# Constant products at the ends of two linear attentions, a first gathering in halves, and three pieces of work moved ahead

**Profile.** How to read it: one execution, slowest core, us unless ns; L and a number is a source line. 1 busy time by engine, 2 the same in 40 slices (tenths; PEclk the granted TensorE clock), 3 DMA queues, 4 the chain that set the end, 5 groups by cost and what they waited for, 6 DMA issues and landing times. The chain is left out here.

```text
span 2372.3 us, 37468 instructions
## 1 busy us (share of the span) xinstructions
PE 2240.7 (94%) x12335; PEld 1840.1 (78%) x12335; DVE 1847.1 (78%) x2016; ACT 1538.7 (65%) x2044; POOL 45.8 (2%) x56
## 2 busy tenths in 40 slices
PE   7989889998998999999988899999999999999997
PEld 6778567776776899987757688888888888888886
DVE  4655689997757556566667699999999999999996
ACT  4554489996643544456443587777777777777785
POOL 0000000000003000000003000000000000000000
PEclk9999999999998999999998899999999999999999
DMA  8534199997630465556500599999999999999992
GB/s 291 164 112 137 51 364 371 367 370 257 193 105 2 140 188 184 185 176 174 166 1 24 205 360 351 362 347 361 348 356 352 358 351 354 361 347 374 334 374 93
DMA packets 280618, 593.73 MB, mean 250 GB/s; under 512 B 26273, under 2 KB 39489, under 8 KB 280385
## 3 DMA queue, kind: packets, MB, share of 16 engines
q1 hardware_dynamic: 280512, 592.33, 70.3%
HBM read 591.21 MB, written 1.05 MB: 250 GB/s over the span
## 5 line engine op out<-in xcount | busy, mean ns | idle before, releaser
L418 DVE TENSOR_TENSOR ring_lo<-ring,ring_hi 128x1024 fp32r<-128x1024 f32 (+1 forms) x1120 | 1337.7, 1216 | 274.8 <-ACT ring_hi L413 213.7
L413 ACT ACTIVATE ring_hi<-ring 128x1024 fp32r<-128x1024 f32 (+1 forms) x1120 | 1162.8, 1056 | 408.8 <-PE psum L436 387.2
L434 PE MATMUL psum<-ring_hi,xg_hi 128*128 128x512 f32 x896 | 355.3, 397 | 5.9 <-PEq L191 3.5
L436 PE MATMUL psum<-ring_hi,xg_lo 128*128 128x512 f32 x896 | 350.5, 391 | 0.0
L435 PE MATMUL psum<-ring_lo,xg_hi 128*128 128x512 f32 x896 | 349.7, 390 | 0.0
L434 PE MATMUL psum<-ring_hi,xT_hi 128*128 128x512 f32 (+2 forms) x512 | 201.9, 394 | 17.0 <-DVE ring_lo L418 10.7
L434 PEld LDWEIGHTS psum<-ring_hi,xg_hi 128*128 128x128 f32 x896 | 169.0, 189 | 39.8 <-issue 3.7
L436 PE MATMUL psum<-ring_hi,xT_lo 128*128 128x512 f32 (+2 forms) x512 | 198.1, 387 | 0.0
L435 PE MATMUL psum<-ring_lo,xT_hi 128*128 128x512 f32 (+2 forms) x512 | 198.1, 387 | 0.0
L436 PEld LDWEIGHTS psum<-ring_hi,xg_lo 128*128 128x128 f32 x896 | 168.7, 188 | 36.0
L435 PEld LDWEIGHTS psum<-ring_lo,xg_hi 128*128 128x128 f32 x896 | 169.1, 189 | 33.6
(11 more groups left out here) (549 smaller groups left out, 3219.2 us busy)
## 6 DMA issues: line engine op xcount, KB each, us to landing
ring<-in_moe_w_gate_dram SPq DMA_DIRECT2D x224, 512.0 KB, 5.3
ring<-in_moe_w_up_dram SPq DMA_DIRECT2D x224, 512.0 KB, 5.5
ring<-in_moe_w_down_dram SPq DMA_DIRECT2D x224, 512.0 KB, 4.9
ring<-in_w_in_dram SPq DMA_DIRECT2D x76, 512.0 KB, 4.9
ring<-in_w_gate_dram SPq DMA_DIRECT2D x64, 512.0 KB, 5.5
ring<-in_w_up_dram SPq DMA_DIRECT2D x64, 512.0 KB, 5.2
ring<-in_w_down_dram SPq DMA_DIRECT2D x64, 512.0 KB, 5.3
ring<-in_ffn_w_gate_dram SPq DMA_DIRECT2D x28, 512.0 KB, 3.9
```

Source lines behind the costliest of these rows:

```text
L413: sc.activation(raw_view(ring_hi, FINE, num, a, width), raw_view(ring, RAW, num, a, width), ACT.Copy) \
L418: v.tensor_tensor(raw_view(ring_lo, FINE, num, a, width), raw_view(ring, RAW, num, a, width), raw_view(ring_hi, FINE, num, a, width).bitca ...
L434: pe.matmul(out_, lhsT[0], rhs[0], start=start, stop=False)
L436: return pe.matmul(out_, lhsT[1], rhs[0], start=False, stop=stop)
```

**Timings so far.**

| | before |
|---|---|
| median of three runs | 2382.86 us |
| profiled execution | 2374.43 us, span 2372.3 us |
| granted clock, mean | 0.977 |
| TensorE busy | 2240.7 us (94%) |
| VectorE busy | 1847.1 us (78%) |
| ScalarE busy | 1538.7 us (65%) |
| granted clock 776 to 778 us | 0.50 |
| granted clock 1322 to 1324 us | 0.50 |
| granted clock 1332 to 1334 us | 0.50 |

**Reference program.**

```
# first block
z = rms_norm(x, g_mix) @ w_in
q, k, v, su, sv, ga, gb = split(z)
y_sgu = spatial_gating(gelu(su), gelu(sv), w_s, b_s, ...) @ w_sgu_out
# second block, layers i = 0, 1
lb_p = softmax(hgrn_lb_logits, axis=0)
lower_bounds = cumsum(lb_p, axis=0) - lb_p[0]        # 0 for layer 0
u = rms_norm_2(h, norm_attn[i]) @ w_in[i]
o_c = gla_mixer(...)                                  # chunked gated linear attention
f = lb + (1 - lb) * sigmoid(z);  o_d = hgrn2 with log f, (1 - lb) * sigmoid(-z)
h = h + concat(o_a, o_b, o_c, o_d) @ w_out[i]
h = h + (swiglu(c) if i == 0 else moe_swiglu(c, top 2 of 8 experts))
```

**Modification.** Constant products are added: nine before the last unit's crossing, nine before the last couple's values, four at the end of each linear attention; four before and nine after the first gathering, and eight instead of five after the token counts of the second mixture. The gathering is evicted in two halves. The lower bounds of layer 1 are computed beside the input product of that layer. In the first block one weight piece is split beside the transposes, and the spatial mixing comes earlier among the pieces of the input product.

```diff
-    def take_early():
-        got = [p for p in to_take[:ws.AHEAD] if isinstance(p, Piece)]
+    def take_early(most=ws.AHEAD):
+        got = [p for p in to_take[:most] if isinstance(p, Piece)]
...
-    def transposes(jobs, width, dst, scale=None, most=None):
+    def transposes(jobs, width, dst, scale=None, most=None, early=()):
...
             def _(e):                       # vector; scalar has make_his
+                make_los(e, early)
...
-                       flat(dst), scale=gain[:], most=most)
+                       flat(dst), scale=gain[:], most=most, early=take_early(1) if most else ())
...
                     @block.tensor           # first_gather
+                        keep_busy(7, 4)
                         e.wait_ge(d.sem, d.at(1))
-                        g.inc(gather_rows(xn, disp))
+                        for c in range(2):
+                            g.inc(gather_rows(xn, disp, range(4 * c, 4 * c + 4)))
+                        keep_busy(7, 9)
...                                          # vector and scalar evict each half (ks)
+                            l.inc(v.tensor_tensor(xg_lo[:, ks, :], gathered_psum[:, ks, :], xg_hi[:, ks, :].bitcast(F32), ALU.subtract))
+                            h.inc(sc.activation(xg_hi[:, ks, :], gathered_psum[:, ks, :], ACT.Copy))
...
                 def vector_beside(e):       # input product of the hybrid layer
+                    if layer:
+                        step(v.tensor_tensor(ex_sum[:], hg_logits[:, 0, :], hg_logits[:, 1, :], ALU.max))
+                        step(v.tensor_tensor(ex[:], hg_logits[:], row_bc(ex_sum[:], [LAYERS]), ALU.subtract), lb_ready)
...
+                    if layer:
+                        e.wait_ge(lb_exp.sem, lb_exp.at(1))
+                        step(v.tensor_tensor(ex_sum[:], ex[:, 0, :], ex[:, 1, :], ALU.add))
+                        step(v.reciprocal(ex_sum[:], ex_sum[:]))
+                        step(v.tensor_tensor(lb[:], ex[:, 1, :], ex_sum[:], ALU.mult))
+                        step(v.tensor_scalar(top[:], lb[:], -1.0, 1.0, ALU.mult, ALU.add))
...                                          # the same operations leave the stage ahead of the linear attentions
                     def crossing(n):
-                        e.wait_ge(decayed.sem, decayed.at(n + 1))
                         e.wait_ge(exped.sem, exped.at(min(n + 2, len(units))))
+                        if n == len(units) - 1:
+                            e.wait_ge(cross_ok.sem, cross_ok.at((n - 1) // 2))
+                            keep_busy(4, 9)
+                        e.wait_ge(decayed.sem, decayed.at(n + 1))
...
                     def attended(m):
+                        if m == len(couples) - 1:
+                            e.wait_ge(cross_ok.sem, cross_ok.at(couples[m][0] // 2 + 1))
+                            keep_busy(4, 9)
                         e.wait_ge(sums.sem, sums.at(m + 1))
...
                     for m in (len(couples) - 2, len(couples) - 1):
                         attended(m)
+                    keep_busy(4, 4)
...
-                    keep_busy(7, 13 if stacked else 5)
+                    keep_busy(7, 13 if stacked else 8)
...
-                    yield from idle(7)      # tensor_beside, before the spatial mixing
+                    yield from idle(4)
...
-                    yield from idle(8)      # vector_beside
+                    yield from idle(3)
```

More of the change, by code:

```diff
@@ L530, in _ @@
             def _(e):
+                make_his(e, early)
                 for g, group in enumerate(groups):
@@ L1095, in take_group, with gather_rows @@
         return group
-    def gather_rows(xn, dispatch):
-        for k in range(KT):
+    def gather_rows(xn, dispatch, ks=range(KT)):
+        for k in ks:
             for h in range(HALVES):
@@ L1165, in _ @@
                         d.inc(make_dispatch(disp, 0))
-                        e.wait_ge(h.sem, h.at(1))
-                        l.inc(v.tensor_tensor(xg_lo[:], gathered_psum, xg_hi[:].bitcast(F32), ALU.subtract))
+                        for c in range(2):
+                            ks = slice(4 * c, 4 * c + 4)
+                            e.wait_ge(h.sem, h.at(c + 1))
+                            l.inc(v.tensor_tensor(xg_lo[:, ks, :], gathered_psum[:, ks, :], xg_hi[:, ks, :].bitcast(F32), ALU.subtract))
                     @block.scalar
                     def _(e):
-                        e.wait_ge(g.sem, g.at(1))
-                        h.inc(sc.activation(xg_hi[:], gathered_psum, ACT.Copy))
+                        for c in range(2):
+                            ks = slice(4 * c, 4 * c + 4)
+                            e.wait_ge(g.sem, g.at(c + 1))
+                            h.inc(sc.activation(xg_hi[:, ks, :], gathered_psum[:, ks, :], ACT.Copy))
             def tensor(e):
@@ L2003, in hybrid_mixers @@
         lam = tmp(L2, "lam", [P, 2])
+        if layer:
+            lb, top = (hg_logits[:, n, :] for n in range(2))
         lam_init = 0.8 - 0.6 * math.exp(-0.3 * layer)
@@ L2059, in hybrid_mixers @@
                     sums2, root2 = tmp(prep, "ss_final", [P, HALVES]), tmp(prep, "root_final", [P, HALVES])
+                if layer:
+                    ex, ex_sum = tmp(prep, "lb_exp", [P, LAYERS, MH * HD]), tmp(prep, "lb_sum", [P, MH * HD])
+                lb_ready, lb_exp = S("bounds_max_ready"), S("bounds_exp")
                 xss, xrt, rinv = (tmp(prep, n, [P, HALVES]) for n in ("ss", "rms", "rinv"))
@@ L2151, in vector_beside @@
                     step(v.tensor_scalar(lam[:, 0:1], lam[:, 0:1], -lam_init, None, ALU.add))
-                    yield from idle(2)
+                    yield
+                    if layer:
+                        e.wait_ge(lb_exp.sem, lb_exp.at(1))
[3 more added lines that the diff above has]
+                        step(v.tensor_scalar(top[:], lb[:], -1.0, 1.0, ALU.mult, ALU.add))
+                    yield
                     for i, (s_, q) in enumerate(((ss_w, sq_w), (ss_t, sq_t[:]))):
@@ L2223, in scalar_beside @@
                     exp_ready.inc(sc.activation(dots[:], dots[:], ACT.Exp))
+                    if layer:
+                        e.wait_ge(lb_ready.sem, lb_ready.at(1))
+                        lb_exp.inc(sc.activation(ex[:], ex[:], ACT.Exp))
                     yield from idle(2)
@@ L2482, in hybrid_mixers @@
             ab, mn = (tmp(short, n, [P, HALVES, MH * GLA_DK]) for n in ("gabs", "gmin"))
-            lb, top = (tmp(short, n, [P, MH * HD]) for n in ("lower_bound", "lb_max"))
-            ex = tmp(short, "lb_exp", [P, LAYERS, MH * HD])
             sg = tmp(short, "sigmoid", [P, HALVES, MH * HD])
@@ L2487, in hybrid_mixers @@
                 "transposed", "rank_copied", "keys_ready", "router_ready", "gate_abs", "gate_log"))
-            sig, one_more, soft, sg_ok, lb_ready, lb_exp, f_ready, flog_ready, copied, zeroed = (S(n) for n in (
-                "gates_ready", "gates_plus_one", "gates_log", "sigmoid_ready", "bounds_max_ready", "bounds_exp", "forget_ready",
+            sig, one_more, soft, sg_ok, f_ready, flog_ready, copied, zeroed = (S(n) for n in (
+                "gates_ready", "gates_plus_one", "gates_log", "sigmoid_ready", "forget_ready",
                 "forget_log", "bank_copied_act", "zeros_written"))
@@ L2514, in _ @@
                     step = make_step(e)
-                    if layer:
-                        step(v.tensor_tensor(top[:], hg_logits[:, 0, :], hg_logits[:, 1, :], ALU.max))
-                        step(v.tensor_tensor(ex[:], hg_logits[:], row_bc(top[:], [LAYERS]), ALU.subtract), lb_ready)
                     e.wait_ge(turned_ok.sem, turned_ok.at(1))
@@ L2529, in _ @@
                     step(v.tensor_scalar(mn[:], lg[:], 0.0, 1.0 / GLA_TAU, ALU.min, ALU.mult))
[L2530 to L2535, removed]
                     e.wait_ge(log_ready.sem, log_ready.at(1))
@@ L2557, in _ @@
                     sig.inc(sc.activation(k1, uc("rf"), ACT.Exp, scale=-1.0))
-                    if layer:
-                        e.wait_ge(lb_ready.sem, lb_ready.at(1))
-                        lb_exp.inc(sc.activation(ex[:], ex[:], ACT.Exp))
                     e.wait_ge(turned_ok.sem, turned_ok.at(2))
@@ L2660, in crossing @@
                     def crossing(n):
+                        e.wait_ge(exped.sem, exped.at(min(n + 2, len(units))))
+                        if n == len(units) - 1:
+                            e.wait_ge(cross_ok.sem, cross_ok.at((n - 1) // 2))
+                            keep_busy(4, 9)
                         e.wait_ge(decayed.sem, decayed.at(n + 1))
-                        e.wait_ge(exped.sem, exped.at(min(n + 2, len(units))))
                         for k, m in enumerate(of_unit[n]):
```

**Estimate beforehand.** TensorE was taken to set the pace everywhere the change touches, by its clock or by waits for VectorE and GpSimd chains. Terms 7.6 + 3 + 1.5 + 4 = 16 us, taken as 15: 2368 us, range 2359 to 2377.

**After the run.** The kernel needs nearly the same time, 0.49% less.

The changed kernel takes 2367.49 us (median of seven runs, 2359.8 to 2369.78) against 2376.75 us for the kernel before (seven runs, 2374.64 to 2383.15). The ratio is 0.9951, with an interval of 0.9939 to 0.9963: 11.6 us less (8.8 to 14.5). The two medians by themselves differ by 9.3 us, which lies in that interval.

What follows compares the result with a forecast made beforehand.

Steps and rivals of the forecast that it cites:

- Linear attentions: Ends of both linear attentions: constant products fill the waits and hold the clock; about 3.8 us per layer, 7.6 for two.
- the full fall of 13.7 us: End of layer 0's linear attention: granted clock goes from 1.00 to 0.50 and stays until about 779.5 us, 13.7 in all.
- Bounds of layer 1: Lower bounds leave a VectorE chain for an input product where VectorE has idle time; about 3 us go.
- First gathering: Gathering to first expert weight: halves about 1 us, held clock counted 1.5, added products ahead may cost 1; net 1.5.
- First block: Early split shortens the 4.45 us wait by about 2; earlier spatial mixing takes about 2 from the 2.86 us wait.
- The strongest way against it: Clock falls anyway, added products outside waits cost about 0.43 us each, moved VectorE work delays input product; near 2390 us.

**Why the kernel became faster, and where the prediction was right and wrong.**

The main cause is the constant products: they keep TensorE's granted clock at 1.00 where it used to fall to 0.50. With all of them left out of the changed kernel, the rest of the change measured 0.9990 of the kernel before (0.9978 to 1.0002), against 0.9951 (0.9939 to 0.9963) with them. Those of the two linear attentions alone measured 0.9976, or 5.7 us of the 11.6; everything around the first gathering alone, products and halves, measured 0.9985, or 3.6 us. In every run with the linear products the clock over the two ends was 1.00, in every run without them 0.73 to 0.87. The work that was only moved, the bounds of layer 1 and that of the first block, changed the time by nothing that these runs can measure.

The Trainium skill, page "TensorE: Matmul & The Clock Gate", Part 1, states that the array's clock is gated between half and full rate by how busy the engine has been. The traces agree in the two levels, 0.50 and 1.00 (1.2 and 2.4 GHz), and in a fall behind idle time: the clock of the kernel before is low from 765.8 to 779.4 us, right behind the wait of 2.04 us that ends at 765.23. One weight matmul is 0.63 us long at the lower level and 0.39 us at the upper one.

The prediction took a gain of 15 us and named 2368 us; the kernel took 2367.49, and 11.6 us less by the ratio. That the total came so close is luck: the gain was overestimated by 3 to 6 us, and the kernel before, 2382.86 us in the three runs that the forecast started from, has a median of 2376.75 in seven, so that the two errors cancel. Of the four terms the linear attentions and the gathering came; the bounds and the first block, together 7 us of the 16, did not.

- **Linear attentions, forecast 7.6 us: right in mechanism, somewhat large.** Alone they measured 5.7 us (2.6 to 8.6). The wait of 2.04 us before the last crossing is filled, and TensorE's weights of the next stage run at 0.39 us each at once; they start at 772.40 us of the trace instead of 774.33 (1.0 us of that lead was there at 757 us, before the waits). The traces give the size. From the last copy of a crossing ahead of that wait to the next stage's first scaled output (757.92 to 785.60 us in the kernel before) it is 24.4 us at all six ends with these products, in three kernels, and 26.5 to 27.8 us at all ten without: 2.1 to 3.4 us each, where 3.8 was forecast. Two things were left out. The forecast took the full fall of 13.7 us for granted, but at some ends of the other kernels the clock is low for less. And the four products that close the stage are not inside a wait: from the last useful product to the next stage's first weight matmul it is 1.15 us instead of 0.61.
- **Bounds of layer 1, forecast 3 us: wrong.** The step that failed is that they would go "into an input product where VectorE has idle time". The stage that they left did get shorter: its chain from the low-rank copy to the step that forms the log gate (`lg<-gabs,gmin`) takes 3.26 to 3.46 us in the three kernels with the move and 5.56 to 6.07 us in the five without. But the place they came to is in the middle of the compression network, where TensorE uses weight pieces fast and waits for VectorE to split them: the moved reciprocal of 1.75 us and its neighbours hold up one split, TensorE waits 2.44 us where its longest wait was 0.59, and the granted clock falls to 0.50 behind it. From the network's first matmul to the first 512-column weight matmul behind it takes 15.64 to 15.65 us in the three kernels with the move and 12.80 us in the five without. The 2.84 us lost there take up all of what the stage gave. Idle time averaged over the stage was not idle time at this point. Alone the move measured 0.9998 (0.9988 to 1.0008), and the change without it 0.9946 (0.9929 to 0.9963).
- **First gathering, forecast 1.5 us: right in sign, the size open.** The term was 3.6 us alone (0.5 to 6.4), so that 1.5 is not excluded. The traces tell halves from products, though no run was made of either alone. From the dispatch matrix to the first expert weight it is 9.58 to 10.24 us in the four kernels with neither, 9.32 us in the one with the halves and without products, and 7.72 to 8.22 us in the three with both; the wait ahead of that weight is 3.51 to 3.60, 2.65 and 1.17 to 1.18 us. So the halves give about 0.9 us, as forecast (about 1), and the rest comes with the products. Not foreseen was that the products ahead would have the clock at 1.00 for the gathering itself, which takes 3.73 us in all three kernels with them and 5.42 to 6.07 us in the others. The cost of those ahead was forecast as 1 us; by the traces it is at most 1.4 us, as the dispatch matrix comes 2.01, 2.95 and 3.25 us behind the token places with them, and 1.87 to 2.42 us without.
- **First block, forecast 4 us: wrong.** The early split and the earlier spatial mixing alone measured 1.0001 (0.9990 to 1.0011). Two steps failed. The first is that an earlier start of the first product would last. TensorE does start 2.5 us earlier and reaches the full clock sooner, but then it waits 1.5 us for a piece whose transfer is issued behind the next stage's small parameter loads and lands at 39.4 us, against 39.8 us in the kernel before (that transfer goes out at 28.8 us there, after the last of those loads). The second is that the spatial mixing would take about 2 us from the wait of 2.86 us ahead of the first attention: it took 0.66 us, and the wait is 2.19 to 2.20 us in all four kernels with the move. The mixing's last operations (2.15 us) did leave the end of VectorE's row, but a weight split of 1.22 us now stands there ahead of the last copy. What is left is not kept in every trace. In the kernel with these two moves alone, 2.8 us at the first attention are 0.9 us at 290 us, and in the changed kernel 3.4 us are 0.9 us, each time where the clock is at 0.50; the change without its constant products, which has the same two moves, still leads by 2.4 us at 564 us. But there the kernel with the moved bounds alone, which lacks them, leads by 2.7 us, so that single traces cannot tell what is kept; the repeated runs leave at most 2.4 us.
- **The strongest way against it**, that the clock falls all the same and the time ends near 2390 us, did not come: the clock was 1.00 over both ends and from the gathering to the first expert weight. Two parts of it did, and were small: the moved VectorE work delays the input product (by 2.84 us), and the four products that close each linear attention lengthen the stage (by 0.5 us).

**What to carry to other kernels.**

Where TensorE waits for a short chain of other engines and the granted clock falls behind that wait, products of constants inside the wait can cost nothing and give back the slow matmuls of the stage that follows; here they were worth 5.7 us at two places. Products behind the last useful one are not inside a wait: four of them cost 0.5 us. Work that is to be moved beside another stage should be put where the engine is idle at that very instruction, read from the timeline, since a stage with much idle time can still have one place where everything waits for that engine. An earlier start is worth only what the next transfer's landing leaves of it.

**What was not expected of the hardware.**

The moment at which the clock falls, and whether it falls, moves from trace to trace with the same instructions. At the start of layer 0's linear attention, which the first-block change does not touch, the kernel before fell early, its clock being 0.64 over 724 to 727 us; the kernel with the first-block change alone fell later and stayed low over the exponents, as its windows show:

```profile
724.00:727.00 3.00, 1.53 (x14) 1.17 (x13) 1.77 (x5) 0.68 (x2) 0.41 (x1) 1.00 0.00 0
727.00:730.00 3.00, 3.00 (x12) 1.68 (x12) 1.79 (x5) 2.94 (x7) 0.00 (x0) 0.63 0.01 3
730.00:733.00 3.00, 1.43 (x5) 0.71 (x4) 1.32 (x3) 0.73 (x2) 0.00 (x0) 0.50 0.00 0
733.00:736.00 3.00, 2.96 (x4) 1.51 (x5) 1.74 (x4) 1.14 (x3) 0.00 (x0) 0.50 0.02 5
```

That trace lost about 4.4 us between 726 and 755 us of the kernel before, though the repeated runs of the two kernels do not differ. Behind the second mixture's first expert TensorE waits 2.43 us for a weight split: in the changed kernel (up to 1331.92 us) the clock stays at 1.00, in the kernel with the gathering's changes alone (up to 1343.16 us) it is 0.50 from 1342.9 us on. So a pair of single traces can differ by several microseconds at places that a change does not touch. The sizes above are therefore taken from the repeated runs, and from traces only where several kernels agree. The Trainium skill, in the same page and part as above, states that the window in which activity is watched is free-running, so that the number of slow matmuls at a kernel's start varies from run to run. Here it is the fall in the middle of a kernel that varies: the same instructions have a clock of 0.64 over 724 to 727 us in one trace and 1.00 in the other. A free-running window would do that, but of the window itself these traces show nothing.
